# Cross attention: values times output weights formed first, in place of the weights

## What was changed

The value gemm is turned: it writes values by channel (`VH`, `VL2`, high and low parts) instead of by memory row (`VA`), 8 units of 256 columns in place of 4 of 512. For each tile number n, TensorE then multiplies the values of one head with the part of one output weight block that belongs to it (`values(n)`); ScalarE and VectorE write the product's high and low parts over those same weights. The turned probabilities become the operand of the output gemm directly (`OP_HI`, `OP_LO`), and the gemm takes them by tile. The stages of each engine are merged into one with a fixed order. One more pair of halves of `xo`'s weights has its low part written by VectorE.

```diff
--- before.py
+++ after.py
@@ -67,14 +67,14 @@
     SHARED["gl_" + later] = (earlier, int(total))
 
 for later, earlier, total in (e.split() for e in (
-        "gm r_turn 8, dec r_sc 8, tr r_o 8, la r_kv 7, c1 r_back 8, ex r_qkt 8, rt r_root 8, trc r_hi 8, e1 r_trig 2,"
+        "gm r_turn 8, dec r_sc 8, tr r_o 8, la r_kv 7, c1 xw_lo 8, ex r_qkt 8, rt r_root 8, trc xv_hi 8, e1 r_trig 2,"
         "ag r_scr 8, ss r_var 8, kk r_on 8, s r_rst 8, lt r_g 8, ct r_ang 1, in0 rq_in 128, in1 rv_in 128, v0 glu_z 16,"
         "par rc_in 32,av s5_prm_t 1,q s5_cp_t 1").split(",")):
     SHARED["dn_" + later] = (earlier, int(total))
 
 for later, earlier, total in (e.split() for e in (
-        "sg_w xa_s 8, sg_mm xa_t 8, sg_t xa_o 8, sg_gl xa_pt 8, sg_root xa_hi 8, sg_hi xa_e 32, sg_wt xa_nm 8,"
-        "sg_var xa_p 8, sg_vn xa_lo 8, sg_y r_ab 16, sg_lo r_rot 8, su_in0 xa_q0 64, su_in1 xa_q1 64").split(",")):
+        "sg_w xa_s 8, sg_mm xa_t 8, sg_t xw_mm 8, sg_gl xw_hi 8, sg_root xa_hi 8, sg_hi xa_e 32, sg_wt xa_nm 8,"
+        "sg_var xa_p 8, sg_vn xa_lo 8, sg_y r_ab 16, sg_lo r_rot 8, su_in0 xa_q0 64, su_in1 xa_q1 64, xw_lo r_back 8, xv_hi r_hi 8").split(",")):
     SHARED[later] = (earlier, int(total))
 
 
@@ -337,7 +337,7 @@
     add_gemm("out_ret", w_out, cols(0, D), "tok", TT, row0=0, engine="dve")
     add_gemm("xq", I["xa_wq"][0], cols(0, D), "ch", L, half_first=True)
     add_gemm("xk", I["xa_wk"][0], cols(0, D), "ch", MEM)
-    add_gemm("xv", I["xa_wv"][0], cols(0, D), "tok", MEM // P)
+    add_gemm("xv", I["xa_wv"][0], cols(0, D), "ch", MEM, engine="dve")
     for name in ("xk", "xv"):
         gemms[name].operand = (M_HI, M_LO)
     add_gemm("xo", I["xa_wo"][0], cols(0, D), "tok", TT, engine="dve")
@@ -421,7 +421,7 @@
             yield time
             dve_low_part(dve, r)
 
-    LATER_HALVES = tuple(r for name, n, m in (("glu", 1, 1), ("out_s5", 0, 3), ("xk", 0, 2), ("xv", 0, 2), ("xo", 1, 1), ("pch", 0, 3), ("ptok", 0, 3), ("out2", 0, 2))
+    LATER_HALVES = tuple(r for name, n, m in (("glu", 1, 1), ("out_s5", 0, 3), ("xk", 0, 2), ("xv", 0, 2), ("xo", 0, 2), ("pch", 0, 3), ("ptok", 0, 3), ("out2", 0, 2))
                          for r in range(2 * (gemms[name].first_block + n), 2 * (gemms[name].first_block + n + m)))
 
     def dve_split_later(dve, name, times, skip=0):
@@ -466,7 +466,7 @@
         ks = (range(KT - 1), range(KT - 1, KT)) if apart else (range(KT),)
         return [(i, part, k) for k in ks for i, part in enumerate(parts)]
 
-    def pe_gemm_steps(pe, name, ready=(), operand=None, banks=(), first_hi=None, last_tile=None, passes_from=10 ** 6, second_half=None, low_apart=False):
+    def pe_gemm_steps(pe, name, ready=(), operand=None, banks=(), first_hi=None, last_tile=None, passes_from=10 ** 6, second_half=None, low_apart=False, folded=None):
 
         g = gemms[name]
         for s, v in ready:
@@ -484,6 +484,8 @@
             if b != last:
                 pe.wait_ge(*w_split(2 * b + 2))
                 last = b
+                if folded:
+                    pe.wait_ge(*folded(XH * (b - g.first_block + 1)))
             if callable(operand):
                 for s, v in operand(a):
                     pe.wait_ge(*s(v))
@@ -1856,14 +1858,15 @@
 
 
     KA = at("KA", "extra", 7168, [P, KT, MEM])
-    VA = at("VA", "stage", 8192, [P, 2, D])
+    VH = at("VH", "stage", 8192, [P, KT, MEM], F32R)
+    VL2 = (at("VLa", "x", 16384, [P, KT // 2, MEM], F32R), at("VLb", "x", 28928, [P, KT // 2, MEM], F32R))
     QTL = at("QTL", "x", 0, [P, 2, KT, P])
     PM = at("PM", "x", 8192, [P, 2, XH, MEM])
-    PT = at("PT", "x", 16384, [P, 8, P])
     XST = at("XST", "x", 20480, [P, 2, 4, XH])
     xa_q = (sem("xa_q0"), sem("xa_q1"))
-    xa_s, xa_nm, xa_e, xa_p, xa_t, xa_pt, xa_o, xa_hi, xa_lo = (
-        sem(n) for n in ("xa_s", "xa_nm", "xa_e", "xa_p", "xa_t", "xa_pt", "xa_o", "xa_hi", "xa_lo"))
+    xa_s, xa_nm, xa_e, xa_p, xa_t, xa_hi, xa_lo = (
+        sem(n) for n in ("xa_s", "xa_nm", "xa_e", "xa_p", "xa_t", "xa_hi", "xa_lo"))
+    xv_hi, xw_mm, xw_hi, xw_lo = (sem(n) for n in ("xv_hi", "xw_mm", "xw_hi", "xw_lo"))
     SCALE = XD ** -0.5
     XK_START, XK_UNIT, XV_START = 4.0 * TT, 0.53, 4.0 * TT + 4.3
 
@@ -1930,15 +1933,27 @@
         for n, (b, a, _, width) in enumerate(g.units):
             yield n + 0.9
             act.wait_ge(*mm_done(g.first + n + 1))
-            c = (b - g.first_block) * HALF
-            act.activation(VA[:, a, c:c + width], PS[:, unit_bank[g.first + n], 0:width], ACT.Copy).then_inc(*bank_act.by(1))
-
-    def pe_attention_scores(pe):
+            act.activation(VH[:, 4 * (b - g.first_block) + a, :], PS[:, unit_bank[g.first + n], 0:width], ACT.Copy)\
+               .then_inc(*xv_hi.by(1))
+
+    def dve_memory_values(dve):
+        g = gemms["xv"]
+        for n, (b, a, _, width) in enumerate(g.units):
+            yield n + 1.0
+            dve.wait_ge(*xv_hi(n + 1))
+            k = 4 * (b - g.first_block) + a
+            nc.vector.tensor_tensor(VL2[k // 4][:, k % 4, :], PS[:, unit_bank[g.first + n], 0:width],
+                                    VH[:, k, :].bitcast(F32), ALU.subtract).then_inc(*bank_dve.by(1))
+
+    def xw_slot(n):
+
+        return (gemms["xo"].first_block + n // XH) % 2, slice(2 * (n % XH), 2 * (n % XH) + 2)
+
+    def pe_attention(pe):
         T = nc.tensor
-        yield 0
-        pe.wait_ge(*bank_act(gemms["xv"].free1_act))
-        for t in range(TT):
-            yield t
+        g = gemms["xv"]
+
+        def scores(t):
             pe.wait_ge(*xa_q[t % 2](16 * (t // 2 + 1)))
             if t >= 2:
                 pe.wait_ge(*xa_e(4 * (t - 1)))
@@ -1948,29 +1963,42 @@
                                    QTL[:, t % 2, 2 * h + k, :], KA[:, 2 * h + k, :], start=k == 0, stop=k == 1)
             ins.then_inc(*xa_s.by(1))
 
-    def pe_attention_outputs(pe):
-        T = nc.tensor
-        for t in range(TT):
-            yield t + 1.1
+        def values(n):
+            slot, ks = xw_slot(n)
+            pe.wait_ge(*w_split(2 * (gemms["xo"].first_block + n // XH) + n % XH // 2 + 1))
+            if n:
+                pe.wait_ge(*xw_lo(n))
+            for m in range(2):
+                cols = slice(m * P, (m + 1) * P)
+                for i in range(3):
+                    for k in range(ks.start, ks.stop):
+                        v = VL2[k // 4][:, k % 4, cols] if i == 2 else VH[:, k, cols]
+                        ins = T.matmul(PS[:, 6 + m, :], v, (W_LO if i == 1 else W_HI)[:, slot, k, :],
+                                       start=i == 0 and k == ks.start, stop=i == 2 and k == ks.stop - 1)
+            ins.then_inc(*xw_mm.by(1))
+
+        def turn(t):
             pe.wait_ge(*xa_p(t + 1))
             if t:
-                pe.wait_ge(*xa_pt(t))
+                pe.wait_ge(*xa_lo(t))
             for c in range(8):
                 ins = T.transpose(PS_T(4)[:, c, :], PM[:, t % 2, c // 2, (c % 2) * P:(c % 2 + 1) * P], ident)
             ins.then_inc(*xa_t.by(1))
-            yield t + 2.1
-            pe.wait_ge(*xa_pt(t + 1))
-            if t:
-                pe.wait_ge(*xa_lo(t))
-            for c in range(8):
-                for m in range(2):
-                    ins = T.matmul(PS_T(6)[:, c, :], VA[:, m, c * P:(c + 1) * P], PT[:, 2 * (c // 2) + m, :],
-                                   start=m == 0, stop=m == 1)
-            ins.then_inc(*xa_o.by(1))
-
-    def act_attention_scores(act):
+
+        pe.wait_ge(*bank_act(gemms["xk"].free1_act))
+        pe.wait_ge(*bank_dve(g.free0_dve + 6))
+        scores(0)
+        pe.wait_ge(*bank_dve(g.free1_dve))
+        scores(1)
         for t in range(TT):
-            yield t + 0.4
+            values(t)
+            turn(t)
+            if t + 2 < TT:
+                scores(t + 2)
+
+    def act_attention(act):
+
+        def probabilities(t):
             act.wait_ge(*xa_nm(t + 1))
             if t >= 2:
                 act.wait_ge(*xa_t(t - 1))
@@ -1979,39 +2007,56 @@
                                ACT.Exp, bias=XST[:, t % 2, 1, h:h + 1], scale=SCALE,
                                accum_out=XST[:, t % 2, 2, h:h + 1]).then_inc(*xa_e.by(1))
 
-    def act_attention_outputs(act):
+        def folded_hi(n):
+            slot, ks = xw_slot(n)
+            act.wait_ge(*xw_mm(n + 1))
+            act.activation(W_HI[:, slot, ks, :], PS[:, 6:8, :], ACT.Copy).then_inc(*xw_hi.by(1))
+
+        probabilities(0)
         for t in range(TT):
-            yield t + 1.2
+            if t + 1 < TT:
+                probabilities(t + 1)
+            folded_hi(t)
             act.wait_ge(*xa_t(t + 1))
-            if t:
-                act.wait_ge(*xa_o(t))
-            act.activation(PT[:, :, :], PS_T(4), ACT.Copy).then_inc(*xa_pt.by(1))
-            yield t + 2.2
-            act.wait_ge(*xa_o(t + 1))
-            act.activation(OP_HI[:, :, t * P:(t + 1) * P], PS_T(6), ACT.Copy).then_inc(*xa_hi.by(1))
-
-    def dve_attention_scores(dve, chain):
```

(50 more changed lines are left out.)

## The computation

```python
h2 = rms_norm(x, norm2_g[l])
m = rms_norm(mem, norm_mem_g[l])
qa = (h2 @ xa_wq[l]).reshape(B, L, XA_HEADS, XA_DH)
ka = (m @ xa_wk[l]).reshape(B, M, XA_HEADS, XA_DH)
va = (m @ xa_wv[l]).reshape(B, M, XA_HEADS, XA_DH)
s = jnp.einsum('blhd,bmhd->bhlm', qa, ka).astype(jnp.float32) * XA_DH ** -0.5
p = jax.nn.softmax(s, axis=-1).astype(va.dtype)
o = jnp.einsum('bhlm,bmhd->blhd', p, va).reshape(B, L, XA_HEADS * XA_DH)
x = x + o @ xa_wo[l]
```

## Baseline

| what | value |
|---|---|
| time, median of 3 runs | 2468.79 us (2466.45 to 2472.6) |
| span of the profiled execution | 2464.8 us |
| TensorE matmul busy | 2380.9 us, 97% of the span |
| VectorE, ScalarE, GpSimd busy | 58%, 28%, 8% |
| TensorE's clock granted, 1056 to 1114 us | 1.00 |
| TensorE busy, 1056 to 1114 us | 53.47 us of 58.00 |
| first scores, first matmul of the output gemm | start at 1040.29 and 1115.42 us |
| VectorE in a tile: greatest; low part of the operand | 1.22 us; 1.23 us |
| VectorE, low part of half a weight block | 2.28 us |
| ScalarE in a tile: 4 exponentials; high part of the operand | 1.94 us; 1.02 us |
| load of X for the output gemm, issue to landing | 13.3 us |

### Its profile

The page is one execution under the profiler, slowest core; times in us unless marked ns, Lnnn a source line. Parts: engine busy times, 40 slices in busy tenths (PEclk is TensorE's granted clock), DMA queues, the critical chain, the costliest instruction groups (busy, mean ns, idle before and its releaser), DMA issues.

```text
span 2464.8 us, 35331 instructions
## 1 busy us (share of the span) xinstructions
PE 2380.9 (97%) x14810; PEld 1984.0 (80%) x14810; DVE 1437.1 (58%) x2444; ACT 679.4 (28%) x1092; POOL 201.6 (8%) x91
## 2 busy tenths in 40 slices
PE   7999999999999999989999999889999999999998
PEld 6887888887888788888887887777888788888887
DVE  5785259928896241351622553765566657777767
ACT  4211112124221031140423335441244432122223
POOL 1100000000000330401100000001000000000000
PEclk9999999999999999999999999999999999999999
DMA  7345652265577425422152352222155556444342
GB/s 231 123 141 183 206 177 98 94 199 169 178 249 230 147 81 201 151 82 78 38 205 79 129 181 67 74 76 104 45 174 185 174 198 223 138 137 137 130 146 92
DMA packets 269201, 354.30 MB, mean 144 GB/s; under 512 B 34961, under 2 KB 159858, under 8 KB 269042
## 3 DMA queue, kind: packets, MB, share of 16 engines
q1 hardware_dynamic: 236066, 301.56, 37.1%
q10 hardware_dynamic: 32976, 50.48, 5.5%
HBM read 244.93 MB, written 107.05 MB: 143 GB/s over the span
## 4 chain that ended last, share of the span: by engine, by line
PE 74%; DVE 12%; DMA 6%; ACT 4%; issue 3%; SPq 1%; ACTq 0%; DVEq 0%
PE PS L516 24%; PE PS L519 16%; PE PS L3324 12%; PE PS L3404 9%; DMA RAW<-in_w_gate_up 2%; DMA LAR<-ret_d 1%; DVE W_LO L416 1%; PE PS L695 1%; PE PS L1947 1%; PE PS L1967 1%; PE PS L2534 1%; PE PS L1317 1%; DMA x_d<-X 1%; PE PS L2529 1%; PE PS L1180 1%
## 5 line engine op out<-in xcount | busy, mean ns | idle before, releaser
L516 PE MATMUL PS<-W_HI,OP_HI 128*128 128x512 f32 (+1 forms) x1152 | 294.3, 398 | 5.6 <-DVE XO L1505 3.2
L516 PE MATMUL PS<-W_LO,OP_HI 128*128 128x512 f32 (+1 forms) x1152 | 279.1, 384 | 0.3 <-DVE W_LO L416 0.3
L516 PE MATMUL PS<-W_HI,OP_LO 128*128 128x512 f32 (+1 forms) x1152 | 278.9, 384 | 0.0
L451 POOL TENSOR_SCALAR W_HI<-RAW 128x2048 fp32r<-128x2048 f32 (+1 forms) x66 | 131.9, 2011 | 1527.3 <-PE PS L516 684.5
L516 PEld LDWEIGHTS PS<-W_HI,OP_HI 128*128 128x128 f32 x1152 | 209.8, 191 | 49.4 <-DVE OP_LO L1466 3.6
L516 PEld LDWEIGHTS PS<-W_LO,OP_HI 128*128 128x128 f32 x1152 | 213.0, 188 | 44.0 <-DVE W_LO L416 0.9
L516 PEld LDWEIGHTS PS<-W_HI,OP_LO 128*128 128x128 f32 x1152 | 212.6, 188 | 42.7 <-issue 0.5
L545 ACT ACTIVATE OST<-PS 128x512 f32<-128x512 f32 (+2 forms) x152 | 85.8, 564 | 438.6 <-PE PS L519 240.0
L416 DVE TENSOR_TENSOR W_LO<-RAW,W_HI 128x2048 fp32r<-128x2048 f32 (+1 forms) x56 | 135.1, 2430 | 85.1 <-POOL W_HI L451 66.8
L519 PE MATMUL PS<-OP_HI,W_HI 128*128 128x512 f32 x704 | 179.0, 396 | 0.0
L519 PE MATMUL PS<-OP_HI,W_LO 128*128 128x512 f32 x704 | 174.2, 389 | 0.0
(11 more groups left out here) (526 smaller groups left out, 3724.9 us busy)
## 6 DMA issues: line engine op xcount, KB each, us to landing
RAW<-in_w_gate_up SPq DMA_DIRECT2D x88, 512.0 KB, 6.3
RAW<-in_w_in SPq DMA_DIRECT2D x28, 1024.0 KB, 6.2
RAW<-in_w_out SPq DMA_DIRECT2D x12, 1024.0 KB, 8.0
LE<-spill_d SPq DMA_DIRECT2D x22, 512.0 KB, 4.5
RAWD<-in_w_down SPq DMA_DIRECT2D x11, 1024.0 KB, 4.9
X<-x_d SPq DMA_DIRECT2D x4, 2048.0 KB, 9.0
x_d<-X SPq DMA_DIRECT2D x2, 4096.0 KB, 17.9
ptok_d<-OST ACTq DMA_DIRECT2D x24, 256.0 KB, 2.0
```

What stands on the lines that cost most here:

```text
L451: nc.gpsimd.tensor_scalar(hi, raw, 1.0, 1.0, ALU.mult, ALU.mult).then_inc(*w_hi.by(1))
L516: ins = nc.tensor.matmul(PS[:, bank, 0:width], act_part[:, k, a * P:(a + 1) * P], w_part[:, slot, k, 0:width], start=start, stop=stop)
```

## Timing with the edit

About level: a run takes 0.34% less time than it did.

The changed kernel took 2461.07 us in the median (2457.84 to 2463.26, 10 runs), beside 2469.22 us (2464.21 to 2473.45, 10 runs) of the kernel before: ratio 0.9966, 95% interval 0.9957 to 0.9975, so 8 us less (6.2 to 10.6). The forecast was 2459.5 us, 2453 to 2467.

The account below looks back on a forecast made before the run. TensorE was taken to bound the kernel, with VectorE's loop the attention's new pace. The attention's terms, 65.2 us, start the output gemm 9.4 us earlier and all later work follows: 2459.5 us, range 2453 to 2467.

Parts of the forecast that it names:

- TensorE's round: TensorE's work per tile in the steady attention: 7.90 us becomes 7.05, a 2.72 us fold replacing the 3.57 us product.
- VectorE's loop: Attention, VectorE and ScalarE in a fixed order: 7.4 us a tile with hand-overs, the new pace instead of TensorE's 7.05.
- The splits of the weights in VectorE's queue: Attention: two weight splits of 2.3 us stand in VectorE's queue; their uncovered part is about 2.9 us.
- The last fold and turn: End of the attention, just ahead of the output gemm: the last tile's fold and turning of probabilities, 3.6 us.
- The sum of the attention: Value gemm's end to output gemm: scores 6.9, seven rounds 51.8, splits 2.9, last fold and turn 3.6, together 65.2 us.
- The start of the output gemm: Output gemm starts by tile, without the last tile's rounding ahead, near 1106 instead of 1115.4 us: 9.4 us less.
- All later work moves along, and the load of X has room: After the output gemm's start: all later work moves with it, TensorE being 97% busy; X's load has 5 us to spare.
- The forecast's strongest case against itself: Attention: hand-overs cost 2 us more each, clock falls in gaps; eight tiles lose 17 us, about 2477 us; slower had 0.06.

## Afterwards

### Why the prediction was right in its time, and where its steps missed

The cause of the outcome. The changed kernel is 8 us faster (ratio 0.9966, interval 0.9957 to 0.9975) because the cross attention and the first unit of the output gemm, the stage, take 71.0 us instead of 82.3 in the traces. These 11.3 us are made of four pieces:

- 4.2 us, the largest, are the output gemm's start by tile. Put alone into the kernel before, it shortened the end of the stage from 13.41 to 9.17 us; taken out of the changed kernel it cost 5.4 us, and 4.2 without a lower clock in the last fold.
- 3.2 us are the rest of the new order. The kernel before with the start by tile takes 76.32 us; the changed kernel with 16 matmuls in each fold instead of 12, which gives TensorE as much work as before, takes 73.13. TensorE's waits are 6.6 and 3.1 us. Which part of the order does it was not tried alone. The traces show what is gone: 3.0 us ahead of the first turn, where the first fold now stands (1.5 of them VectorE's multiplication, 2.73 us beside GpSimd instead of 1.23), and waits of 1.6, 0.9 and 1.1 us in the last two tiles; new are waits for the folds.
- 2.1 us are TensorE's smaller work: 73.13 us with 16 matmuls a fold, 71.04 with 12. In the old order a product cut by as much was worth 3.3.
- 1.8 us are no effect of the change: a low clock at the first turn in the trace before, which the same program did not have in another execution.

That leaves 9.5 us, less 0.4 for the longer value gemm 9.1, inside the 6.2 to 10.6 of the measured times. The medians agree with the order of the pieces (about 4 us for the start by tile in either kernel, 3 for the work), but their intervals overlap; the sizes rest on one trace of each kernel.

Step by step:

- TensorE's round. Foretold: 7.90 us becomes 7.05. From the third tile's scores to the fourth's, with no wait in it, it was 7.10 us. The value gemm was foretold at plus 1.3 us; it took 23.0 us as said, but the wait for the copy of the values to SBUF ahead of the first scores (0.7 us) went, and from the start of the value gemm to the first scores there are only 0.4 us more. The forecast's sum, which starts at the end of the value gemm, has it so.
- VectorE's loop (greatest, exponentials on ScalarE, shares, two low parts) as the new pace. Right in kind, and shown from both sides: with 8 matmuls a fold the rounds stayed at 7.04 us, with 16 they became 7.97. Its size was 7.4 in the forecast and 7.04 in the trace. The term was mis-sized because it added VectorE's durations of up to 1.25 us, while three of its instructions a round have the next one start after 1.13 to 1.14 us, and because it put 0.16 us of hand-overs on top. By chance the two loops are level, 7.04 and 7.10 us.
- The splits of the weights in VectorE's queue. Foretold: 2.9 us not covered by other work. Measured: waits of 1.29 and 1.92 us ahead of the third and fourth fold, and rounds of 8.74 and 9.24 us, 3.9 us over 7.04. With the splits moved to GpSimd these waits vanished, so their cause is shown; the attention still grew by 2 us, because VectorE's multiplication beside GpSimd took 5.32 us instead of 1.23 and the clock fell behind that wait.
- The last fold and turn. Foretold 3.6 us, measured 5.2, as the granted clock was 0.67 after a wait of 3.04 us.
- The sum of the attention. From the first scores to the gemm 65.2 us were foretold and 65.5 measured, and that is luck: seven rounds at 7.04 instead of 7.4 are 2.5 us less; the last fold is 1.6 us more, the splits 1.0, the first round (7.41 us) 0.4, the two scores 0.2 less.
- The start of the output gemm. The rounding of the last tile no longer stands ahead of it, as foretold. What the forecast left out is that the gap of 2.4 us had also cost 1.6 us of low clock in the gemm's first unit (granted 0.76; 1.00 after). Against that, it counted from a trace whose first turn had 1.8 us of low clock that the change does not remove. The two cancel: 9.4 us foretold, 9.1 in the traces without those 1.8.
- All later work moves along, and the load of X has room. TensorE had no wait for X or a bank in the gemm; X landed 12.9 us after its issue. That the gain reaches the end is shown by the medians, 8 us. Single traces cannot show it: from the second unit to the end they take 1339.6 to 1346.7 us.
- The forecast's strongest case against itself was that each hand-over from the fold to its low part costs 2 us more than counted and the clock falls in the gaps, 17 us in all. The hand-overs were cheaper than counted. The clock did fall, and cost 1.4 us in the last fold and turn.

The weakest step is one of weight. The forecast opens with the saved TensorE work and gives the gemm's start by tile one sentence and no price of its own. In the measurements the start by tile is the largest piece, because a queue on VectorE takes over as soon as TensorE has less to do, and because what TensorE saves in a stretch full of waits it can lose to a lower clock.

### What to carry to other kernels

When work is taken off the engine that is full, find the next loop in the queues before pricing it, from start to start and not by durations; here the second loop was level with the first, and giving TensorE back 7 us of work cost 2. Look at the end of a stage first: a gemm that waits for the last tile of its operand pays the last tile's whole chain and then starts at a low clock, and a wait by tile removes both (4.2 us in the kernel before, 4.2 to 5.4 in the changed one) without changing any arithmetic. Before moving work to an idle GpSimd, see what VectorE does on SBUF at that time: here a multiplication of 1.23 us became one of 5.32.

### What the hardware showed

- Less work can take as long. In the last product of the kernel before, 32 instructions took 3.84 us; cut to 24, with the same 1.1 us wait just ahead of it and 1.8 instead of 0.9 us of wait ahead of the turn before, it took 4.39, at a granted clock of 0.65. In the changed kernel the last fold and turn took 5.22 us with 20 instructions at a granted clock of 0.67 and 4.52 us with 24 at 1.00. The clock has two levels, 1.2 and 2.4 GHz, and 0.51 over the whole of the smallest fold and its turn (5.00 us) is nearly all at the low one. The Trainium skill, page "TensorE: Matmul & The Clock Gate", section "What's actually happening", says that the gate is set by how busy the engine has been; the traces agree: the same place had 1.00, 0.67 and 0.51 with waits of 1.67, 3.04 and 4.08 us ahead of it. They do not make it a matter of the last wait alone: two more traces had 0.67 after 2.57 us and 0.55 after 2.98.
- It is also a matter of the execution: after waits of 3.10 and 3.01 us in the same program the granted clock over 6 us was 0.72 and 1.00.
- VectorE beside GpSimd: a multiplication with both operands in SBUF took 5.32 us instead of 1.23 beside a subtraction of GpSimd, and 2.82 and 2.73 in two traces beside its write of a high part; where it had started 0.12 us ahead of that write it took 1.22, and the write 2.86 instead of 1.90. A reduction from PSUM kept its 1.23 us.
- Consecutive VectorE instructions of 1024 fp32 columns start 1.13 to 1.14 us apart where none waits, although each is recorded as 1.22 us.
